# Output products of two transformer blocks: half-row weight slabs and products 512 columns wide

**Trace summary.** How to read it: one execution, slowest core, us unless ns; L and a number is a source line. 1 busy time by engine, 2 the same in 40 slices (tenths; PEclk the granted TensorE clock), 3 DMA queues, 4 the chain that set the end, 5 groups by cost and what they waited for, 6 DMA issues and landing times. The chain is left out here.

```text
span 3793.3 us, 44398 instructions
## 1 busy us (share of the span) xinstructions
PE 3481.6 (92%) x17148; PEld 2347.0 (62%) x17148; DVE 1741.7 (46%) x3034; ACT 1082.6 (29%) x1677; POOL 38.6 (1%) x42
## 2 busy tenths in 40 slices
PE   7999987999988999996999987999999989999998
PEld 5766673444456866683444455676766766767666
DVE  7756533221237766633211234456644334666433
ACT  4243321110124243321100123444332134433321
POOL 1000000000001000000000000000000000000000
PEclk9999998999998999997999998999999989999999
DMA  5521128999934521128999933112212231222122
GB/s 200 186 86 53 66 97 338 422 424 423 424 129 153 190 90 56 60 83 338 422 424 424 423 153 108 56 51 67 89 67 70 97 109 45 66 73 84 67 92 86
DMA packets 129210, 653.65 MB, mean 172 GB/s; under 512 B 21973, under 2 KB 32213, under 8 KB 61945
## 3 DMA queue, kind: packets, MB, share of 16 engines
q1 hardware_dynamic: 129016, 651.05, 44.2%
HBM read 632.60 MB, written 14.72 MB: 171 GB/s over the span
## 5 line engine op out<-in xcount | busy, mean ns | idle before, releaser
L1624 PE MATMUL ps<-normed_T_hi,ring_split 128*128 128x512 f32 (+1 forms) x1952 | 626.9, 403 | 19.4 <-PEq L259 14.0
L1624 PEld LDWEIGHTS ps<-normed_T_hi,ring_split 128*128 128x128 f32 (+1 forms) x1952 | 365.0, 190 | 122.2 <-issue 41.3
L1624 PE MATMUL ps<-normed_T_lo,ring_split 128*128 128x512 f32 (+1 forms) x976 | 385.5, 395 | 0.0
L2268 PE MATMUL ps<-normed_T_hi,ring_split 128*128 128x512 f32 x1024 | 336.5, 410 | 8.9 <-DVE branches L2530 7.6
L1899 DVE TENSOR_TENSOR ring_split<-weight_ring,ring_split 128x2048 fp32r<-128x2048 f32 x76 | 173.9, 2289 | 171.9 <-ACT ring_split L1783 171.6
L2268 PEld LDWEIGHTS ps<-normed_T_hi,ring_split 128*128 128x128 f32 x1024 | 193.1, 192 | 81.5 <-issue 32.7
L1624 PEld LDWEIGHTS ps<-normed_T_lo,ring_split 128*128 128x128 f32 (+1 forms) x976 | 185.2, 190 | 41.3
L2268 PE MATMUL ps<-normed_T_lo,ring_split 128*128 128x512 f32 x512 | 202.9, 396 | 0.0
L1679 PE MATMUL ps<-branches 128*128 128x512 f32 x384 | 173.2, 593 | 3.4 <-issue 3.0
L1225 PE MATMUL ps<-weight_ring,projected 128*64 128x512 f32 x768 | 167.9, 593 | 0.0
L1783 ACT ACTIVATE ring_split<-weight_ring 128x2048 fp32r<-128x2048 f32 x76 | 144.7, 1909 | 66.1 <-DMA weight_ring<-in_w_slabs 58.3
(11 more groups left out here) (420 smaller groups left out, 6310.3 us busy)
## 6 DMA issues: line engine op xcount, KB each, us to landing
weight_ring<-in_w_slabs SPq DMA_DIRECT2D x78, 1024.0 KB, 4.9
weight_ring<-in_w_exp_gate SPq DMA_DIRECT2D x48, 1024.0 KB, 16.2
weight_ring<-in_w_exp_down SPq DMA_DIRECT2D x48, 1024.0 KB, 12.3
weight_ring<-in_w_exp_up SPq DMA_DIRECT2D x48, 1024.0 KB, 20.0
weight_ring<-in_w_branch_gate SPq DMA_DIRECT2D x32, 1024.0 KB, 4.9
spare_weights<-in_w_exp_up SPq DMA_DIRECT2D x32, 1024.0 KB, 21.1
spare_weights<-in_w_exp_gate SPq DMA_DIRECT2D x32, 1024.0 KB, 20.4
spare_weights<-in_w_exp_down SPq DMA_DIRECT2D x32, 1024.0 KB, 15.7
```

Source lines behind the costliest of these rows:

```text
L1624: ins = e.matmul(dst, lhs(k, m), rhs(k, m), start=k == 0 and m == 0, stop=k == KD - 1 and m == 2)
L2268: ins = e.matmul(dst, lhs(k, m), rhs(k, m), start=k == 0 and m == 0, stop=k == KD - 1 and m == 2)
```

**Starting point.**

- time, median of 3 runs: 3784.49 us (3784.47 to 3788.79)
- span of the profiled execution: 3793.3 us (the records hold no separate time for it)
- mean granted TensorE clock: 0.962 of full speed
- PE busy: 3481.6 us, 92% of the span
- VectorE busy: 1741.7 us, 46%
- ScalarE busy: 1082.6 us, 29%
- matmuls of 128x256 on merged_hi and merged_lo: 768 in the first block, 768 in the second, 384 in each layer
- TensorE idle until VectorE had written merged_lo: 3.1 us in 2 waits in the first block, 3.1 us in 2 waits in the second
- VectorE idle until TensorE had filled PSUM, at the additions of the output products: 67.4 us in 32 waits (first block), 54.0 us in 28 waits (second)

**Reference program.**

```python
# first block (then a mixture of experts and an embedding follow in the layer)
merged = jnp.sum(gates * jnp.einsum('bsnc,ncd->bsnd', branches, w_branch[i]), axis=2)
x = x + merged @ w_out[i]

# second block (the end of a layer)
merged = (jax.nn.sigmoid(ma) * (ya @ w_br_a)
          + jax.nn.sigmoid(mb) * (yb @ w_br_b)
          + jax.nn.sigmoid(mc) * (yc @ w_br_c))
return x + gate[:, None] * (merged @ w_out)
```

**Modification.** The slabs of the output weight hold 512 rows and 512 columns now, in the order: columns 0 to 511 with the upper rows (kh = 0), then with the lower rows (kh = 1), then the same for columns 512 to 1023. A step multiplies 128 tokens by one slab: 4 x 3 matmuls of 512 columns. The sum of a product stays in its PSUM bank over two slabs, so four banks are in use for each half of the columns (2, 3, 4, 5 and then 0, 1, 6, 7), and only the steps with kh = 1 are evicted, 128 by 512 at once. The waits for merged tiles are now one per k. The host lays out the weight accordingly. The first block's part:

```diff
             for i in range(16):
-                step("out", "V", None, i=i, t=i % 4, slab=16 + i // 4)
+                step("out", "V" if i // 4 % 2 else None, None, i=i, t=i % 4, slab=16 + i // 4, kh=i // 4 % 2, c=i // 8)
...
+            def bank_of(i):
+                return ((2, 3, 4, 5), (0, 1, 6, 7))[steps[i]["c"]][steps[i]["t"]] if steps[i]["kind"] == "out" else i % 2
...
-                        kind, b = st["kind"], i % 2
-                        if i >= 2:
+                        kind, b = st["kind"], bank_of(i)
+                        if i >= 2 and kind != "out":
                             e.wait_ge(s[steps[i - 2]["taken"][0]], steps[i - 2]["taken"][1])
...
+                            hi, lo = (w.rearrange("p (k n) -> p k n", k=4) for w in (hi, lo))
                             c = slice(st["t"] * P, (st["t"] + 1) * P)
-                            for ks in (range(KD - 1), range(KD - 1, KD)):
-                                if st["i"] == 0:
-                                    e.wait_ge(s["merged_ready"], ks[-1] + 1)
-                                ins = products(PS[:, b, 0:256], lambda k, m: (merged_lo if m == 2 else merged_hi)[:, k, c], lambda k, m: (lo if m == 1 else hi)[:, k, :], ks)
+                            for k in range(4 * st["kh"], 4 * st["kh"] + 4):
+                                if st["i"] in (0, 4):
+                                    e.wait_ge(s["merged_ready"], k + 1)
+                                for m in range(3):
+                                    ins = e.matmul(PS[:, b, :], (merged_lo if m == 2 else merged_hi)[:, k, c], (lo if m == 1 else hi)[:, k % 4, :], start=k == 0 and m == 0, stop=k == KD - 1 and m == 2)
...
-                            cols = slice((st["i"] // 4) * 256, (st["i"] // 4 + 1) * 256)
-                            if st["i"] == 0:
+                            cols = slice(st["c"] * 512, (st["c"] + 1) * 512)
+                            if st["i"] == 4:
                                 e.wait_ge(s["x_loaded"], 16 * NT)
-                            e.tensor_tensor(X[:, st["t"], cols], residual[st["t"]][:, cols], PS[:, b, 0:256], ALU.add).then_inc(s["dense_vector"], 1)
+                            e.tensor_tensor(X[:, st["t"], cols], residual[st["t"]][:, cols], PS[:, b, :], ALU.add).then_inc(s["dense_vector"], 1)
```

The second block's part is the same on the merged2 tiles; its eviction has two operations, and its temporary is twice as wide:

```diff
-            row_out, tmp_out = T[:, 0:1024], T[:, 1024:1536].rearrange("p (b n) -> p b n", b=2)
+            row_out, tmp_out = T[:, 0:1024], T[:, 1024:2048].rearrange("p (b n) -> p b n", b=2)
...
-                            if st["i"] == 0:
+                            if st["i"] == 4:
                                 e.wait_ge(s["x_loaded"], 32)
-                            e.tensor_tensor(tmp_out[:, i % 2, :], PS[:, b, 0:256], row_out[:, c], ALU.mult).then_inc(s["dense_vector"], 1)
+                            e.tensor_tensor(tmp_out[:, i % 2, :], PS[:, b, :], row_out[:, c], ALU.mult).then_inc(s["dense_vector"], 1)
                             e.wait_ge(s["dense_vector"], st["taken"][1])
                             inner(e.tensor_tensor(X[:, t, c], X[:, t, c], tmp_out[:, i % 2, :], ALU.add))
```

More of the change, by code:

```diff
@@ L1354, in step @@
             def step(kind, taker, gives=None, **kw):
-                taken = counted("dense_scalar" if taker == "S" else "dense_vector")
+                taken = counted("dense_scalar" if taker == "S" else "dense_vector") if taker else None
                 if kind == "silu":
@@ L1500, in layer2_stage @@
                     weights("out")
-                out_at.append(step("out", "V", None, slab=len(slab_cols) - 1, t=i % 4, i=i))
+                out_at.append(step("out", "V" if i // 4 % 2 else None, None, slab=len(slab_cols) - 1, t=i % 4, i=i, kh=i // 4 % 2, c=i // 8))
             slabs = len(slab_cols)
@@ L1560, in layer2_stage @@
             for i, st in enumerate(steps):
-                if st["kind"] == "rope":
-                    bank_of.append(None)
+                if st["kind"] in ("rope", "out"):
+                    bank_of.append(((2, 3, 4, 5), (0, 1, 6, 7))[st["c"]][st["t"]] if st["kind"] == "out" else None)
                     bank_before.append(None)
@@ L1661, in dense @@
                         elif kind == "out":
-                            hi, lo = k_cols(w_hi, slice(0, 256)), k_cols(w_lo, slice(0, 256))
+                            hi, lo = (w.rearrange("p (k n) -> p k n", k=4) for w in (w_hi, w_lo))
                             c = slice(st["t"] * P, (st["t"] + 1) * P)
-                            for ks in (range(KD - 1), range(KD - 1, KD)):
-                                if st["i"] == 0:
-                                    e.wait_ge(s["merged_ready"], ks[-1] + 1)
-                                ins = products(PS[:, b, 0:256], lambda k, m: (merged2_lo if m == 2 else merged2_hi)[:, k, c], lambda k, m: (lo if m == 1 else hi)[:, k, :], ks)
+                            for k in range(4 * st["kh"], 4 * st["kh"] + 4):
+                                if st["i"] in (0, 4):
+                                    e.wait_ge(s["merged_ready"], k + 1)
+                                for m in range(3):
+                                    ins = e.matmul(PS[:, b, :], (merged2_lo if m == 2 else merged2_hi)[:, k, c], (lo if m == 1 else hi)[:, k % 4, :], start=k == 0 and m == 0, stop=k == KD - 1 and m == 2)
                         ins.then_inc(s["dense_ready"], 1)
@@ L1980, in evict @@
                         elif kind == "out":
-                            t, c = st["t"], slice((st["i"] // 4) * 256, (st["i"] // 4 + 1) * 256)
-                            if st["i"] == 0:
+                            t, c = st["t"], slice(st["c"] * 512, (st["c"] + 1) * 512)
+                            if st["i"] == 4:
                                 e.wait_ge(s["x_loaded"], 32)
-                            e.tensor_tensor(tmp_out[:, i % 2, :], PS[:, b, 0:256], row_out[:, c], ALU.mult).then_inc(s["dense_vector"], 1)
+                            e.tensor_tensor(tmp_out[:, i % 2, :], PS[:, b, :], row_out[:, c], ALU.mult).then_inc(s["dense_vector"], 1)
                             e.wait_ge(s["dense_vector"], st["taken"][1])
@@ L2131, in step @@
                 name = "dense_scalar" if by == "S" else "dense_vector"
-                counts[name] += 1
+                counts[name] += 1 if by else 0
                 steps.append(dict(kind=kind, taken=(name, counts[name]), by=by, **kw))
@@ L2277, in dense @@
                             e.wait_ge(s["slab_lo"], st["slab"] + 1)
-                            c = slice(0, 256) if kind == "out" else slice(P * st["half"], P * st["half"] + P)
-                            hi, lo = k_cols(ring_hi[:, st["slab"] % 3, :], c), k_cols(ring_lo[:, st["slab"] % 3, :], c)
+                            hi, lo = ring_hi[:, st["slab"] % 3, :], ring_lo[:, st["slab"] % 3, :]
+                        if kind == "gate":
+                            c = slice(P * st["half"], P * st["half"] + P)
+                            hi, lo = k_cols(hi, c), k_cols(lo, c)
                         if kind == "turn":
@@ L2855 @@
     padded = _np.concatenate([w2, _np.zeros(w2.shape[:2] + (1,), w2.dtype)], 2)
-    laid["w_slabs_2"] = slabs(_np.concatenate([padded[:, :, _np.concatenate(order2)], laid.pop("w_out_2")], 2))
+    halves = lambda v: v.reshape(DEPTH, 2, 4, P, 2, 512).transpose(0, 4, 1, 3, 2, 5).reshape(DEPTH, 4, P, 2048)
+    laid["w_slabs_2"] = _np.concatenate([slabs(padded[:, :, _np.concatenate(order2)]), halves(laid.pop("w_out_2"))], 1)
     sides = _np.stack([laid.pop(n) for n in ("w_br_c_2", "w_br_b_2", "w_br_a_2")], 1)
@@ L2864 @@
     laid["w_dt"] = w1[:, :, Z_DT:Z_DT + 8].reshape(DEPTH, KD, P, 8).transpose(0, 2, 1, 3).reshape(DEPTH, P, KD * 8)
-    for n in ("w_branch_gate", "w_out"):
-        laid[n] = slabs(laid[n])
+    laid["w_branch_gate"] = slabs(laid["w_branch_gate"])
+    laid["w_out"] = halves(laid["w_out"])
     laid["p"] = laid["p"][:, 0].transpose(0, 2, 1).reshape(DEPTH, 2, P, S).transpose(0, 2, 1, 3)
```

**Effect.** Change in run time: -0.45%.

The changed kernel takes 3770.85 us (median of 5 runs, 3768.52 to 3772.0) against 3786.43 us for the kernel before (5 runs, 3784.47 to 3798.19): a ratio of 0.9955, 95% interval 0.9944 to 0.9966. It is faster by 0.45%. The prediction said 3770 us.

The account below looks back on a forecast made before the run. TensorE was taken as the limit in the output products, all of the gain on the path. 10 + 6 - 1.6 = 14.4 us less, 3784.5 to about 3770 us, 8 times in 10 between 3765 and 3777 us.

Parts of the forecast that it names:

- Width: Output products: 192 matmuls of 512 columns replace 384 of 256, about 2.5 us less per run, 10 us over four.
- Early start: Before the output products: they follow the last gate directly, not waiting for seven merged tiles; 1.5 us per run, 6 us.
- The half-row slabs as the condition of the early start: Output products: first four groups want only tiles 0 to 3, later tiles are wanted some 11 us on.
- Wider last eviction: Before the next norm: last eviction twice as wide, plus 0.26 us in first block, 0.52 in second, 1.6 us in all.
- Slabs keep up: Output products: slabs keep size and number, each used for about 11 us, so loads and splits keep up.
- The other side: In and after the output products: lower clock from denser matmuls costs 18 us, ending at 3788 us; slower given 0.02.

**Why the prediction was right.**

The kernel became faster by 15.6 us (3786.4 to 3770.9 us, ratio 0.9955), where 14.4 us had been forecast. The main cause has two parts, both in the output products that run four times: matmuls of 512 instead of 256 columns (10.0 us) and products that start right behind the last gate instead of waiting for the last merged tiles (7.2 us). Behind the products, 1.4 us were given back, most of it by wider last evictions.

- **Width: right, and of the size that was forecast.** The step was that matmuls of 256 columns follow each other every 0.120 us and those of 512 columns every 0.227 us, so that half as many of them save 2.5 us in each run of the stage. With the 512-column matmuls alone cut in two again, the products took 46.63 us instead of 44.13 us in every run of the stage: 2.50 us each, 10.0 us in all. With the late start in both kernels it is the same 2.50 us (46.30 against 43.80). The Trainium skill ("TensorE: Matmul & The Clock Gate", section "Back-to-back issue gap") gives, for matmuls in isolation and at the full clock, a spacing of the columns over 2.4 GHz plus 2.5 ns, which is 109 and 216 ns. The traces show 120 and 227 ns in this stream, where each matmul has its own weight load; the measurement decides. An estimate from that page's spacing would have been 0.5 us for each run of the stage, where 2.5 us were measured.
- **Early start: right in kind, too small in size.** The step was that the first group no longer waits for seven of eight merged tiles, and it was put at 1.5 us a run, 6 us in all. With that wait alone put back, the four stretches from the last gate to the next norm grew from 213.15 to 220.36 us and the kernel took 3781.2 us: 1.8 us a run, 7.2 us in all. The term was read from the idle time of 1.57 us before the first product, which counts from the modelled end of the gate's last matmul, 3.60 us after the first of its eight branch matmuls in the second block. But these start 0.43 us apart, so the next matmul can go on after 3.44 us, and the pause was 1.73 us (1.70 us in the first block). The rest, some 0.1 us, is a slower restart behind a pause: the third product of 512 columns started 0.54 us after the first, where two spacings are 0.45 us. In the changed kernel the third product starts 3.90 us after the first branch matmul, which is 8 x 0.43 + 2 x 0.227 us and leaves no pause. The 2.13 us between the recorded starts overstate the gain, as the first product is booked some 0.4 us before the gate is through.
- **The half-row slabs as the condition of the early start: right.** When the kernel before was given waits tile by tile and nothing else, it started as early but stopped 0.97 us at the eighth tile, and won 0.5 us a run on average instead of 1.8 us.
- **Wider last eviction: right.** 1.6 us were forecast and the tails behind the products grew by 1.4 us (0.24 us in each run of the first block, 0.38 and 0.53 us in the second). The 0.38 us prove little: that tail took 8.62 and 9.08 us in two kernels that have the same code there. The operation of 512 columns took 0.69 us, that of 256 columns 0.42 to 0.43 us. The Trainium skill ("VectorE: DVE Perf Modes", section "The TRN2 errata — SBUF-src ops pay a fixed extra latency per instruction") has (N + 151) / 0.96 ns for a float32 addition, 691 ns at 512 elements and, as an estimate from it, 424 ns at 256. The trace agrees.
- **Slabs keep up: right.** TensorE is busy for 44.12 of 44.12 us of products in the changed kernel. With width and start both taken back, and slabs and banks left as changed, products and gap were those of the kernel before (46.30 and 5.17 us) and the ratio was 1.0001 (0.9991 to 1.0011).
- **The other side (a lower granted clock under denser matmuls, in and after these stretches) did not come.** The granted clock is 1.00 throughout the products before and after. Outside the stretches TensorE was busy at the lower of the two levels (1.2 GHz) for 154.1 us after the change and for 173.0 us before it.

The terms as measured are 10.0 + 7.2 - 1.4 = 15.8 us; the forecast had 10 + 6 - 1.6. These sizes come from the stretches of one trace per kernel. Whole times show both parts, but less exactly: the kernel with both the narrow matmuls and the late start put back took 8.8 us more than the one with only the late start put back, and 11.3 us more than the one with only the narrow matmuls put back. One thing stays open: the kernel with only its matmuls cut back to 256 columns was quicker as a whole (ratio 0.9964, 0.9950 to 0.9978) than its stretches explain (0.9986). In its profiled execution TensorE ran longer at the higher granted clock and was busy for 12.4 us less than in that of the kernel before, in code that is the same in all kernels; why more of it was granted, and whether the edit has a part in it, is not shown.

**What to carry to other kernels.**

Look at the spacing of matmul starts per column, not at busy time: a TensorE that is busy all the time at 256 columns still had 5% to give at 512. Where a product consumes tiles that an earlier stage finishes one by one, order the contraction so that the first several groups touch only early tiles; finer waits alone move the stall a few matmuls on. When the gain is under half a per cent, compare short stretches between fixed instructions and not spans: these differed by up to 12 us in untouched code, and most of that went with the granted clock. And take an idle time before a matmul with care: the distance between starts showed a pause of 1.73 us where the idle time said 1.57.

**What the runs showed of the hardware.**

- A matmul of the `fp32r` kind in this stream costs a fixed 13 ns or so beside its columns (2 x 0.120 - 0.227 us), and it costs that also when two in a row use the same stationary tile. Every matmul here has its own weight load, so the 13 ns belong to the two together; no run has a matmul without a load.
- A matmul of plain float32 tiles, 512 columns wide (the branch product of the gates), stands in the trace as two matmuls 0.43 us apart, so it costs 0.86 us; one on `fp32r` tiles costs 0.227 us.
- The first matmul behind those float32 ones is booked before it can work: it starts 0.03 us after the last of them and takes 0.79 us instead of 0.39, and the third starts 3.90 us after the first of the eight (8 x 0.43 + 2 x 0.227).
- The mean granted clock and the time of an execution go together: among 27 executions of the kernel before, 0.962 went with 3793.6 to 3795.7 us, 0.965 and 0.966 with 3784.3 to 3787.1 us, and the one with 0.967 took 3781.05 us.
- The tail behind the first layer of the second block took 8.62 us in the kernel before and 9.08 us in the one with the fine waits, which has the same code there; 9.00 us in the changed kernel, 9.07 us with the late start put back, and 9.66 and 9.67 us in the two with matmuls cut to 256 columns. The other three tails agreed to 0.02 us among kernels with the same evictions. Why this one varies is not shown.
